# Interleaving the high and low rows of each half operand, with 544 columns split as 256 and 288

## What was changed

Each row of a half operand is now stored as 544 high values and then 544 low ones, so a row's step is 4,352 bytes for either. The two matmuls of `product` take 256 columns and then 288, and the place in PSUM moves by 32 columns accordingly. The weights' ring starts 128 bytes later; five small tiles packed into one make the room for it.

```diff
-WIDE = 288
+NEAR = 256
...
         for i, a in quad_at.items():
-            t_hi[i] = place(f"t{i}_hi", [P, 4, HALF], F32R, offset=a)
-            t_lo[i] = place(f"t{i}_lo", [P, 4, HALF], F32R, offset=a + QUAD // 2)
+            both = place(f"t{i}", [P, 4, 2, HALF], F32R, offset=a)
+            t_hi[i], t_lo[i] = both[:, :, 0, :], both[:, :, 1, :]
             if i in (T1_, T2_, T3_, T4_):
-                t_raw[i] = place(f"t{i}_raw", [P, 4, HALF], F32, offset=a + QUAD // 2)
+                t_raw[i] = place(f"t{i}_raw", [P, 4, 2, HALF], F32, offset=a)[:, :, 1, :]
...
         at[0] += 4 * P * KT * 4
+        at[0] += 128
         ring = at[0]
...
-        sums = place("sums", [P, 9], F32)
-        means = place("means", [P, 9], F32)
-        power = place("power", [P, 9], F32)
-        rstds = place("rstds", [P, 9], F32)
-        neg_half = place("neg_half", [P, 9], F32)
+        nines = place("nines", [P, 5, 9], F32)
+        sums, means, power, rstds, neg_half = [nines[:, i, :] for i in range(5)]
...
         def region(r):
-            a = (r + 1) * BANK - WIDE
+            a = (r + 1) * BANK - NEAR
             return psf[:, a:a + HALF]
...
-                        for at_, n in ((0, WIDE), (WIDE, HALF - WIDE)):
+                        for at_, n in ((0, NEAR), (NEAR, HALF - NEAR)):
                             i = mm(region(r)[:, at_:at_ + n], s[j][:, k, :], b[operand][:, k, at_:at_ + n],
```

## The computation

```python
def mixer_layer(x, conv_buf, s_prev, pos, g, w_in, conv_w, w_a, w_r, w_o, log_gamma):
    h = rmsnorm(x, g)
    p = h @ w_in                      # 1024 -> 9216 columns
    hc, b, c, z_a, q, k, v, z_r, g_a, g_r = jnp.split(p, split_at, axis=-1)
    ...
    a = ((b * conv) * jax.nn.silu(z_a)) @ w_a
    ...
    o, s_new = retention(qr, kr, vr, s_prev.astype(jnp.float32), log_gamma)
    r = (head_norm(o) * jax.nn.silu(z_r)) @ w_r
    merged = jax.nn.sigmoid(g_a) * a + jax.nn.sigmoid(g_r) * r
    return x + merged @ w_o, new_buf, s_new
```

## The kernel as it stood

| what | value |
|---|---|
| time, median of 3 runs | 2286.81 us (2286.67 to 2287.59) |
| the profiled execution, its own time | 2288.06 us |
| its span in the profile | 2286.2 us |
| granted TensorE clock, mean | 0.998 |
| busy: PE, PEld | 2264.9 us (99%), 2243.5 us (98%) |
| busy: DVE, ACT, POOL | 1381.9 us (60%), 869.7 us (38%), 904.7 us (40%) |
| matmuls of `product` (L1610) | 3 x 3808 |

### Profiler output for the unedited kernel

The page is one execution under the profiler, slowest core; times in us unless marked ns, Lnnn a source line. Parts: engine busy times, 40 slices in busy tenths (PEclk is TensorE's granted clock), DMA queues, the critical chain, the costliest instruction groups (busy, mean ns, idle before and its releaser), DMA issues.

```text
span 2286.2 us, 40644 instructions
## 1 busy us (share of the span) xinstructions
PE 2264.9 (99%) x17005; PEld 2243.5 (98%) x17005; DVE 1381.9 (60%) x1486; ACT 869.7 (38%) x1366; POOL 904.7 (40%) x603
## 2 busy tenths in 40 slices
PE   7999999999999999999999999999999999999998
PEld 7999999999999999999999999999999999999998
DVE  6776777556663565643476776774566636556434
ACT  6433333344444443322233333334334444333133
POOL 3555665566555300000037556654665551000000
PEclk9999999999999999999999999999999999999999
DMA  8322122234433565554452222223343326656444
GB/s 301 86 67 70 52 76 66 80 122 134 134 104 108 202 227 182 190 164 125 134 173 76 66 62 62 66 66 118 123 134 117 102 88 242 222 194 200 125 152 134
DMA packets 260519, 294.06 MB, mean 129 GB/s; under 512 B 9032, under 2 KB 218224, under 8 KB 260336
## 3 DMA queue, kind: packets, MB, share of 16 engines
q1 hardware_dynamic: 260176, 291.40, 39.4%
q10 hardware_dynamic: 160, 0.05, 0.0%
HBM read 206.84 MB, written 84.57 MB: 127 GB/s over the span
## 4 chain that ended last, share of the span: by engine, by line
PE 94%; issue 2%; DVE 1%; POOL 1%; ACT 1%; DMA 0%; DVEq 0%; ACTq 0%; POOLq 0%
PE ps L1610 61%; PE ps L1652 21%; PE ps L1873 3%; PE ps L1599 2%; PE ps L1661 1%; PE ps L1659 1%; PE ps L1660 1%; PE ps L1756 1%; PE ps L1701 1%; PE ps L1690 1%; POOL s_lo L693 0%; DVE t_lo L1147 0%; PE ps L1672 0%; PE ps L1740 0%; PE ps L1742 0%
## 5 line engine op out<-in xcount | busy, mean ns | idle before, releaser
L1610 PE MATMUL ps<-t_lo,s_hi 128*128 128x288 f32 x3808 | 783.7, 287 | 0.0
L1610 PE MATMUL ps<-t_hi,s_lo 128*128 128x288 f32 x3808 | 780.4, 286 | 0.0
L1610 PE MATMUL ps<-t_hi,s_hi 128*128 128x288 f32 x3808 | 775.5, 285 | 0.6 <-ACT snap L840 0.6
L1610 PEld LDWEIGHTS ps<-t_hi,s_hi 128*128 128x128 f32 x3808 | 581.2, 188 | 1.1 <-issue 1.0
L1610 PEld LDWEIGHTS ps<-t_hi,s_lo 128*128 128x128 f32 x3808 | 581.7, 188 | 0.0
L1610 PEld LDWEIGHTS ps<-t_lo,s_hi 128*128 128x128 f32 x3808 | 579.7, 188 | 0.0
L1180 DVE TENSOR_TENSOR e<-ps,snap 128x544 f32<-128x544 f32 x272 | 195.7, 722 | 498.2 <-PE ps L1610 379.1
L693 POOL TENSOR_TENSOR s_lo<-w_pair,s_hi 128x512 fp32r<-128x512 f32 x136 | 231.3, 1701 | 317.9 <-ACT s_hi L830 317.9
L840 ACT ACTIVATE snap<-ps 128x544 f32<-128x544 f32 x272 | 168.7, 620 | 417.1 <-PE ps L1610 416.7
L830 ACT ACTIVATE s_hi<-w_pair 128x512 fp32r<-128x512 f32 x204 | 127.4, 627 | 161.9 <-PE ps L1610 161.1
L704 POOL TENSOR_TENSOR sA<-w_pair 128x512 f32<-128x512 f32 x68 | 89.2, 1312 | 212.0 <-DVE s_lo L1168 212.0
(11 more groups left out here) (242 smaller groups left out, 3728.0 us busy)
## 6 DMA issues: line engine op xcount, KB each, us to landing
w_pair<-in_w_in_dram SPq DMA_DIRECT2D x136, 512.0 KB, 5.0
w_raw<-in_w_o_dram SPq DMA_DIRECT2D x24, 512.0 KB, 5.2
xs<-x_keep SPq DMA_DIRECT2D x16, 544.0 KB, 6.4
prod_keep<-e SPq DMA_DIRECT2D x16, 544.0 KB, 2.7
v_keep<-e SPq DMA_DIRECT2D x16, 544.0 KB, 6.4
z_keep<-e SPq DMA_DIRECT2D x16, 544.0 KB, 3.8
prod_raw<-prod_keep SPq DMA_DIRECT2D x16, 544.0 KB, 7.8
vT<-v_keep SPq DMA_DIRECT2D x16, 544.0 KB, 7.6
```

Source lines behind the costliest of these rows:

```text
L1610: i = mm(region(r)[:, at_:at_ + n], s[j][:, k, :], b[operand][:, k, at_:at_ + n], start=(FRESH[j] and k == 0 and t == 0), stop=(k == 3 and ...
```

## On the chip

New time over old: 1.0022, so close to no change.

The changed kernel takes 2292.15 us against 2287.07 us before, medians of 13 runs each: a ratio of 1.0022, with a 95% interval of 1.0015 to 1.0029. It is slower by 5.1 us. The profiled execution took 2292.46 us, with a span of 2290.7 us.

What follows compares the result with a forecast made beforehand. TensorE, through the matmuls of `product`, was taken to bound the kernel. Saving 3.5 ns on each of 11,424 matmuls gives 40 us; half of that, 20 us, off 2287.07 us gave 2267 us, range 2235 to 2296 us.

Steps and rivals of the forecast that it cites:

- What bounds the kernel: Whole kernel: TensorE, with the matmuls of `product` carrying 61% of the chain, so only the time per matmul counts.
- the forecast's saving of 20 us: Matmuls of `product`: 3.5 ns saved on each of 11,424 makes 40 us, of which half was counted.
- the price of a phase: Matmuls of `product`: 10.5 ns mean excess taken as 21 ns in every second matmul, where weight load and moving read meet.
- the count: Matmuls of `product` on the weights' phase: half before, one in three after, lowering mean excess from 10.5 to 7 ns.
- The ceiling: Matmuls of `product`: 10.5 ns excess over 11,424 matmuls, 120 us, as the most a better layout can give.
- The rival by which unlike phases collide: `product`: two thirds of matmuls hit instead of half, 20 to 40 us more; slower by over 0.2% had chance 0.21.
- The other rival: Matmul excess is a cost no address touches, so nothing changes; within 0.2% had chance 0.25.
- The hint for it: `row_tile`, with other offsets, shows 166.1 ns for 362.7 columns: 15.0 ns of excess, about the same tenth.
- the half weight: Saving in `product`: 20 of 40 us counted, since the excess need not all come from meeting phases.

## Review

### Why the prediction was wrong

The outcome first. The kernel became 5.1 us slower because the matmuls of `product` start 124.45 ns apart in the mean and no longer 123.90: over 11,424 matmuls 6.3 us. The change adds no work and no wait; it gives up a favourable sequence of addresses. With the interleaving of high and low rows alone a product of 24 matmuls took 2986.7 ns against 2973.6 and the kernel 2293.3 us. With high and low rows mixed as well, but placed so that each read starts at its old place modulo 256 bytes, it took 2973.5 ns and 2286.9 us, with every gap as before. Thereby it is shown that the places of the reads make the interleaving's loss, and not the mixing. The new order of pieces is no way back: alone it made 2993.4 ns and 2296.5 us. No one part of the changed kernel could be undone with a gain (2304.9 us without the new order, 2295.3 without the interleaving, 2293.6 without the ring's move); only undoing both the order and the interleaving leads back to 2286.2 us.

What bounds the kernel was right. The matmuls of `product` carry 61% of the chain before and after, with 0.6 us of idle time in front of them, and the change in their spacing, 6.3 us, covers the 5.1 us by which the time grew. It was also right that addresses, not the number of matmuls, would move it, and that the place of the moving read against the weights matters: moving the weights' ring by 128 bytes alone turned the pattern of gaps by one row, to a tenth of a nanosecond. That the time lay inside the range is no merit of the forecast: it moved the other way than the forecast's saving of 20 us.

The step that failed is the price of a phase, a moving read's start modulo 256 bytes against the weights: "10.5 ns in the mean is 21 ns in every second matmul". It gave each matmul an excess by its own phase, 21 ns on the weights' phase and none on the other, and counted how many would be on the bad one: a half before, a third after. The gaps of the kernel before already speak against it. Of the pieces of 288 columns those on the weights' phase took 129.2 ns in the mean and the others 131.7; of the pieces of 256 columns, 115.8 and 118.9. That is 3 ns in place of 21, and the other way. On one and the same phase, pieces of one width differ by up to 9 ns. Nor does the count give the sum. Three layouts with 288 columns first and a half of the matmuls on the weights' phase cost 2973.6 ns a product (before), 2986.7 (interleaving alone) and 3013.4 (interleaving and the ring's move); with 256 columns first and interleaving, a third (the changed kernel) and two thirds (without the ring's move) cost the same, 2986.9 and 2986.7. What the runs show in its place is that the sequence of places sets the gaps.

The unit of 256 bytes was too short as well. With the new order alone the four rows of a product took 749.1, 761.4, 741.8 and 741.1 ns, though the first and third, and the second and fourth, have the same phases; their starts against the weights are 0, 128, 256 and 384 bytes modulo 512. With the ring moved by 128 bytes too, these times turned by exactly one row. So places modulo 512 bytes tell that layout's rows apart, where places modulo 256 can't; in the kernel before, places modulo 256 were enough.

The ceiling, 120 us that a better layout could give back, failed with it. Some 10.5 ns a matmul are in excess of the streamed columns, at a column per cycle, but none of the arrangements tried brought much of it back: the eight combinations lie between 123.9 and 125.6 ns a matmul, the kernel before among the lowest. When the weight loads read 4 bytes of each partition instead of 512, the gap was 125.0 ns, so the excess is there without the meeting of two long reads, which was to be thinned out. This was one run, and it doesn't tell what a load from one place costs by itself.

The rival by which unlike phases collide, and not like ones, had the right side, but the same wrong price: it gave 2307 to 2327 us, where 2292.15 was measured. The other rival, a cost that no address touches, was nearest in size; at 0.2% addresses touch it after all. The hint for it, about the same tenth of excess in `row_tile`, the other products, with quite other offsets, deserved more than the half weight that it got.

The ring's move, which the prediction priced only inside `product`, has two small effects outside it, shown with the ring moved alone: three pieces of `row_tile` on the tiles `prod` take 496.7 ns for 499.5, about 1.1 us less in the kernel, and the stretch of the last products takes 71.1 us for 70.1. They all but cancel, and the time of that kernel, 2286.2 us, isn't clearly different from before.

What stays open: which circuit makes the gap depend on the sequence of starts, and why places modulo 512 bytes count in some layouts and not in others. The new order always came with a move of 32 columns in PSUM, so no run here separates what the order costs from what that move may cost.

### What to carry to other kernels

Where an engine runs without idle time, take the gaps between starts from the trace and average them by their place in the loop before pricing a change of layout: if matmuls of one shape differ there by a few nanoseconds between unlike addresses, a price of 21 ns for an address can't be right. Here they differed by up to 9 ns, and all layouts tried lay within 1.3% of the stage. Effects of addresses don't add up over the parts of a change: the interleaving, which cost 6 us alone, was worth 3 us beside the new order and the ring's move, so such a change has to be tried whole and undone part by part. An excess over the ideal is a ceiling only for a cause that has been shown to make it.

### What the runs showed of the hardware

TensorE's gaps between float32r matmuls that stream back to back depend on addresses: a pair of 288 and 256 columns takes 239 to 252 ns in the kernel before, and up to 257 ns with the new order alone. They do so with great regularity: in the kernel before, about 99 of 100 gaps lie within a nanosecond of the mean of their place in the product. The timeline of TensorE shows the short pair, as far as its rounding to 10 ns allows: start, time and count of merged matmuls in the kernel before, where each line is a pair of 288 and 256 columns.

```profile
399.92 0.41 PE L1610 MATMUL ps<-t_hi,s_hi 128*128 128x288 f32 x2
400.17 0.41 PE L1610 MATMUL ps<-t_lo,s_hi 128*128 128x288 f32 x2
400.42 0.41 PE L1610 MATMUL ps<-t_hi,s_lo 128*128 128x288 f32 x2
400.66 0.40 PE L1610 MATMUL ps<-t_hi,s_hi 128*128 128x288 f32 x2
400.90 0.41 PE L1610 MATMUL ps<-t_lo,s_hi 128*128 128x288 f32 x2
```

The pair that starts at 400.66 us is the short one, 0.40 us from its first start to its second end where the others take 0.41. Over a whole product the interleaved layout, which has no such pair, costs 13 ns more than the 2974 of the kernel before.

The excess over the columns is large at the 2.4 GHz level: 123.9 ns for a mean of 272 columns, which at a column per cycle are 113.3 ns. The Trainium skill (TensorE: Matmul & The Clock Gate, section "Wait — 56ns, not 53.3ns?") gives about 2.5 ns over the streamed columns for back-to-back matmuls on a warm array; this case's trace does not agree for float32r with a weight load for every matmul, where it shows 10.6 ns in the mean of the kernel before and 6.3 ns even in the short pair (239.2 / 2 less 113.3). Which of the two conditions makes the difference no run here shows.
